# A hybrid decoder layer on eight cores: order of loads, statistics and transposes in the first FFN, down groups, and reload of x

## The diff under test

Seven things change. Only the code for the first FFN of the first sequence gets its own functions for the head.

- The transposes of the first FFN go to banks 4 and 5, and those of tiles 12 to 15 stand among the gate and up steps of block 2.
- GpSimd's first weight load waits for x tile 2; SyncE's loads of x from tile 4 wait for the second up weight, not the third, and go ahead of the constants and lambda vectors. The fourth chunk's gate and up wait for x tile 11, the first down loads for tile 15.
- ScalarE takes the statistics of tiles 4 to 7 behind the third silu of block 0, those of 8 to 11 behind the first and of 12 to 15 behind the third silu of block 1.
- VectorE gets a written-out order for the head.
- The lambda computation goes behind the head.
- The down groups are 6, 4, 6, 6 chunks, before 4, 4, 4, 4, 6.
- The reload of x tile t is issued behind the store of tile t + 8, and the last eight behind all stores, before each behind its own tile's store.

```diff
-GROUPS = [range(0, 4), range(4, 8), range(8, 12), range(12, 16), range(16, 22)]
+GROUPS = [range(0, 6), range(6, 10), range(10, 16), range(16, 22)]
...
-    pt = [[pb[i].bitcast(BF16) for i in two] for two in ((0, 1), (2, 3), (2, 3))]
+    pt = [[pb[i].bitcast(BF16) for i in two] for two in ((4, 5), (2, 3), (2, 3), (0, 1), (2, 3), (2, 3))]
...
@@ SyncE
         for t in range(1, 4):
             sp_x(e, 0, t)
+
+        e.wait_ge(d_wu[NHEAD - 2], 16)
+        for t in range(4, NT):
+            sp_x(e, 0, t)
         for a, b in ((maskb, c_mask), (invf, c_invf)):
...
-        e.wait_ge(d_wu[NHEAD - 1], 16)
-        for t in range(4, NT):
-            sp_x(e, 0, t)
...
             for t in range(NT):
                 e.wait_ge(dve_os, 16 * s + t + 1)
                 e.dma_start(out=y_out[s, t * 128:(t + 1) * 128, :], in_=ostage[:, t % 4, :]).then_inc(d_out[t % 4], 16)
-                if s + 1 < NSEQ:
+                if s + 1 < NSEQ and t >= 8:
+                    sp_x(e, s + 1, t - 8)
+            if s + 1 < NSEQ:
+                for t in range(8, NT):
                     sp_x(e, s + 1, t)
@@ GpSimd
+        if f == 0:
+            e.wait_ge(d_x[2], 16)
         for c in range(NHEAD if f == 0 else NHEAD + 1):
             pool_gate_up(e, f, c)
 
     def pool_ffn_body(e, f):
         if f == 0:
-            e.wait_ge(d_x[7], 16)
+            e.wait_ge(d_x[11], 16)
             pool_gate_up(e, f, NHEAD)
+            e.wait_ge(d_x[NT - 1], 16)
@@ TensorE
+    def pe_first_head(e):
 
         for tq in range(4):
+            if tq < 3:
+                for t in range(4 * tq, 4 * tq + 4):
+                    pe_turn(e, 0, t)
+            pe_hT_block(e, 0, 4 * tq + 3)
+            for c in range(NHEAD):
+                pe_gate_up(e, 0, c, tq)
+                if tq == 2:
+                    for t in ((12,), (13, 14), (15,))[c]:
+                        pe_turn(e, 0, t)
@@ ScalarE
-            if f == 0 and c == 0 and tq < 3:
-                for t in range(4 * tq + 4, 4 * tq + 8):
+            if f == 0 and (c, tq) in ((2, 0), (0, 1), (2, 1)):
+                t0 = 4 + 4 * ((2, 0), (0, 1), (2, 1)).index((c, tq))
+                for t in range(t0, t0 + 4):
                     act_square(e, 0, t)
-                act_root(e, 0, 4 * tq + 4, 4)
+                act_root(e, 0, t0, 4)
+            if f == 0 and (c, tq) == (NHEAD - 1, 3):
+                e.wait_ge(dve_init, 3)
+                e.activation(out=lams[:, 2:4], in_=lams[:, 0:2], func=AF.Exp).then_inc(act_lam, 1)
@@ VectorE
+    def dve_first_head(e):
+        for t in range(5):
+            if t < 4:
+                dve_norm_block(e, 0, t)
+            if t > 0:
+                dve_turn(e, 0, t - 1)
+        for c in range(NHEAD):
+            dve_gate(e, 0, c, 0)
+        for t in range(4, 9):
+            if t < 8:
+                dve_norm_block(e, 0, t)
+            if t > 4:
+                dve_turn(e, 0, t - 1)
+        dve_gate(e, 0, 0, 1)
+        dve_norm_block(e, 0, 8)
+        dve_norm_block(e, 0, 9)
+        dve_gate(e, 0, 1, 1)
+        dve_gate(e, 0, 2, 1)
+        for t in range(8, 12):
+            dve_turn(e, 0, t)
+            if t < 10:
+                dve_norm_block(e, 0, t + 2)
+        dve_norm_block(e, 0, 12)
+        dve_gate(e, 0, 0, 2)
+        dve_norm_block(e, 0, 13)
+        dve_turn(e, 0, 12)
+        dve_norm_block(e, 0, 14)
+        dve_gate(e, 0, 1, 2)
+        dve_turn(e, 0, 13)
+        dve_norm_block(e, 0, 15)
+        dve_turn(e, 0, 14)
+        dve_gate(e, 0, 2, 2)
+        dve_turn(e, 0, 15)
+        for c in range(NHEAD):
+            dve_gate(e, 0, c, 3)
+        dve_lambda(e)
```

More of the change, by code:

```diff
@@ L539, in pe_turn @@
         for dc in range(8):
-            ins = e.transpose(pt[tn % 3][k][:, dc * 128:(dc + 1) * 128], hb[:, k, dc * 128:(dc + 1) * 128], ident[:])
+            ins = e.transpose(pt[tn][k][:, dc * 128:(dc + 1) * 128], hb[:, k, dc * 128:(dc + 1) * 128], ident[:])
         ins.then_inc(pe_tr, 1)
@@ L581, in pe_y_block, with pe_ffn_head @@
             ins.then_inc(pe_down, 1)
-    def pe_ffn_head(e, f, tn, turned):
+    def pe_first_head(e):
         for tq in range(4):
[L586 to L592, removed]
+            if tq < 3:
[7 more added lines that the diff above has]
+                        pe_turn(e, 0, t)
+    def pe_ffn_head(e, f, tn):
+        for tq in range(4):
+            if tq == 0:
                 pe_hT_block(e, tn, NT - 1)
@@ L774, in _ @@
         for s in range(NSEQ):
-            pe_ffn_head(e, 2 * s, 3 * s, 0 if s == 0 else NT)
+            if s == 0:
+                pe_first_head(e)
+            else:
+                pe_ffn_head(e, 2 * s, 3 * s)
             pe_ffn_body(e, 2 * s)
@@ L787, in _ @@
                     pe_turn(e, 3 * s + 2, b - 2)
-            pe_ffn_head(e, 2 * s + 1, 3 * s + 2, NT)
+            pe_ffn_head(e, 2 * s + 1, 3 * s + 2)
             pe_ffn_body(e, 2 * s + 1)
@@ L837, in act_turn @@
         e.wait_ge(pe_tr, tn * 16 + t + 1)
-        e.copy(out=hT[:, :, t * 128:(t + 1) * 128], in_=pt[tn % 3][t % 2].rearrange("p (c t) -> p c t", c=8)).then_inc(act_hT, 1)
+        e.copy(out=hT[:, :, t * 128:(t + 1) * 128], in_=pt[tn][t % 2].rearrange("p (c t) -> p c t", c=8)).then_inc(act_hT, 1)
     def act_final_square(e, s, t):
@@ L968, in _ @@
             act_stat(e, 0, t)
-        e.wait_ge(dve_init, 3)
-        e.activation(out=lams[:, 2:4], in_=lams[:, 0:2], func=AF.Exp).then_inc(act_lam, 1)
         for s in range(NSEQ):
@@ L1011, in dve_turn @@
         e.tensor_copy(out=hT[:, :, t * 128:(t + 1) * 128],
-                      in_=pt[tn % 3][t % 2].rearrange("p (c t) -> p c t", c=8)).then_inc(dve_hT, 1)
+                      in_=pt[tn][t % 2].rearrange("p (c t) -> p c t", c=8)).then_inc(dve_hT, 1)
     def dve_y_block(e, f, g, b):
@@ L1049, in dve_final_part, with dve_ffn_head @@
             dve_final(e, f // 2 - 1, 4 * q + 2 * r + 1)
-    def dve_ffn_head(e, f, tn, turned):
-        for tq in range(4):
[L1053 to L1059, removed]
+    def dve_first_head(e):
[34 more added lines that the diff above has]
+        dve_lambda(e)
+    def dve_ffn_head(e, f):
+        for tq in range(4):
             for c in range(NHEAD):
@@ L1240, in _ @@
         for s in range(NSEQ):
-            dve_ffn_head(e, 2 * s, 3 * s, 0 if s == 0 else NT)
+            if s == 0:
+                dve_first_head(e)
+            else:
+                dve_ffn_head(e, 2 * s)
             dve_ffn_body(e, 2 * s)
@@ L1253, in _ @@
                     dve_norm_block(e, 3 * s + 2, b - 1)
-            dve_ffn_head(e, 2 * s + 1, 3 * s + 2, NT)
+            dve_ffn_head(e, 2 * s + 1)
             dve_ffn_body(e, 2 * s + 1)
```

## The program it belongs to

```python
x = x + 0.5 * swiglu(rmsnorm(x, ffn1_norm), w1_gate, w1_up, w1_down)   # D = 1024, DFF = 2816
h = rmsnorm(x, mix_norm)
p = h @ w_in                     # diff q, k, v | dilated q, k, v
a = differential_attention(...)  # 4 heads, causal, rmsnorm per head
b = dilated_attention(...)       # 8 heads, windows (128,1), (512,4), (2048,16)
x = x + concat(a, b) @ w_out
x = x + 0.5 * swiglu(rmsnorm(x, ffn2_norm), w2_gate, w2_up, w2_down)
y = rmsnorm(x, final_norm)
# swiglu(x) = (silu(x @ gate) * (x @ up)) @ down ; x is (16, 2048, 1024) float32
```

## Where the time went without the edit

| | |
|---|---|
| median of 3 runs | 3018.84 us (3016.2 to 3142.97) |
| the profiled execution's own time | 3014.04 us |
| span of its slowest core (5) | 3012.3 us |
| spans of the 8 cores | 2997.5 to 3012.3 us |
| TensorE matmul busy (PE) | 2843.2 us, 94% |
| VectorE (DVE) busy | 1284.9 us, 43% |
| ScalarE (ACT) busy | 1093.1 us, 36% |
| DMA | 170.48 MB in the queues, mean 57 GB/s |

### Its profile

One profiled execution on the slowest core, in us unless ns is written; L12 is line 12 of the kernel. 1 busy time (PEld: TensorE's weight loads), 2 busy tenths in 40 slices (PEclk: granted clock), 3 DMA queues, 4 the chain that ended last, 5 costly groups with the idle time before them and its releaser, 6 DMA issues.

```text
span 3012.3 us, 54471 instructions; the slowest of 8 cores (2997.5 to 3012.3 us)
## 1 busy us (share of the span) xinstructions
PE 2843.2 (94%) x19216; PEld 1428.3 (47%) x19216; DVE 1284.9 (43%) x2331; ACT 1093.1 (36%) x1726; POOL 209.0 (7%) x364
## 2 busy tenths in 40 slices
PE   5999999888999999999998999999889989999999
PEld 2444444555555444444443444445555554444444
DVE  3443335345343523444354543253544345433335
ACT  3111115577655521111370111166666565111114
POOL 0000010001000000000000000100100010000000
PEclk8899999999999999999999999999999999999999
DMA  7222230211224322222356222301112241122222
GB/s 171 36 43 43 43 57 11 49 24 22 57 59 103 57 56 43 43 36 39 74 174 175 37 30 41 57 29 33 29 30 60 58 111 32 29 42 43 43 36 112
DMA packets 96067, 170.48 MB, mean 57 GB/s; under 512 B 28864, under 2 KB 33088, under 8 KB 95808
## 3 DMA queue, kind: packets, MB, share of 16 engines
q0 software_dynamic: 47232, 86.00, 18.2%
q1 hardware_dynamic: 48576, 81.00, 8.5%
HBM read 215.19 MB, written 25.17 MB: 80 GB/s over the span
## 4 chain that ended last, share of the span: by engine, by line
PE 83%; DVE 5%; issue 4%; ACT 4%; DMA 3%; DVEq 0%; SPq 0%; ACTq 0%
PE pall L558 20%; PE pall L564 19%; PE pall L579 19%; PE pall L629 7%; PE pall L767 4%; PE pall L688 4%; PE pall L634 3%; PE pall L660 2%; PE pall L666 2%; DMA y<-U 2%; PE pall L716 1%; PE pall L540 1%; ACT U L910 1%; DVE junk L1176 1%; DVE U L1181 1%
## 5 line engine op out<-in xcount | busy, mean ns | idle before, releaser
L878 ACT ACTIVATE U<-pall 128x512 f32<-128x512 f32 x352 | 210.1, 598 | 1426.0 <-PE pall L558 1414.4
L558 PE MATMUL pall<-hT,U 128*128 128x512 bf16 x2816 | 676.7, 384 | 9.1 <-ACT hT L838 4.6
L564 PE MATMUL pall<-hT,U 128*128 128x512 bf16 x2816 | 672.6, 382 | 7.4 <-DVE U L1032 7.4
L1032 DVE TENSOR_TENSOR U<-U,pall 128x512 bf16<-128x512 f32 x352 | 241.4, 687 | 962.4 <-PE pall L564 933.5
L579 PE MATMUL pall<-U 128*128 128x512 bf16 x2816 | 619.7, 380 | 5.8 <-DVE x_sb L1023 5.8
L1023 DVE SCALAR_TENSOR_TENSOR x_sb<-pall,x_sb 128x512 f32<-128x512 f32 x640 | 439.4, 690 | 118.4 <-DVE x_sb L1023 62.4
L910 ACT ACTIVATE U<-pall 128x1024 bf16<-128x1024 f32 (+1 forms) x472 | 422.7, 933 | 146.9 <-PE pall L666 78.1
L564 PEld LDWEIGHTS pall<-hT,U 128*128 128x128 bf16 x2816 | 277.6, 99 | 347.5 <-issue 21.3
L558 PEld LDWEIGHTS pall<-hT,U 128*128 128x128 bf16 x2816 | 277.3, 99 | 347.8 <-issue 22.1
L579 PEld LDWEIGHTS pall<-U 128*128 128x128 bf16 x2816 | 274.3, 98 | 330.6 <-issue 9.7
L1147 DVE TENSOR_TENSOR U<-U,maskb 128x1024 bf16<-128x1024 bf16 (+1 forms) x280 | 143.1, 515 | 279.8 <-ACT U L910 279.6
(11 more groups left out here) (82 smaller groups left out, 1606.4 us busy)
## 6 DMA issues: line engine op xcount, KB each, us to landing
U<-ffn_gate POOLq DMA_DIRECT2D x88, 256.0 KB, 4.5
U<-ffn_up POOLq DMA_DIRECT2D x88, 256.0 KB, 5.7
U<-ffn_down POOLq DMA_DIRECT2D x88, 256.0 KB, 6.3
x_sb<-x SPq DMA_DIRECT2D x32, 512.0 KB, 12.2
y<-U SPq DMA_DIRECT2D x32, 512.0 KB, 3.7
U<-w_in POOLq DMA_DIRECT2D x48, 256.0 KB, 5.8
U<-U SPq DMA_DIRECT2D x128, 64.0 KB, 2.0
x_sb<-v_turn SPq DMA_DIRECT2D x16, 512.0 KB, 4.6
```

The lines of the kernel that those rows point to most:

```text
L558: ins = e.matmul(pb[k], lhsT=wg_r[c % 4][:, dc * 128:(dc + 1) * 128], rhs=hT[:, dc, ts], start=dc == 0, stop=dc == 7)
L564: ins = e.matmul(pb[2 + k], lhsT=wu_r[c % 4][:, dc * 128:(dc + 1) * 128], rhs=hT[:, dc, ts], start=dc == 0, stop=dc == 7)
L878: e.activation(out=sg[:, k, :], in_=pb[k], func=AF.Silu).then_inc(act_silu, 1)
L1032: e.tensor_tensor(out=aT[:, c % 8, tq * 512:(tq + 1) * 512], in0=sg[:, k, :], in1=pb[2 + k], op=ALU.mult).then_inc(dve_aT, 1)
```

## Timing with the edit

New time over old: 0.9931, so faster.

The changed kernel takes 3000.32 us (median), against 3018.84 us before: 18.5 us less. The ratio is 0.9931, 95% interval 0.9917 to 0.9946, which is 16 to 25 us. Some executions of either kernel ran some per cent longer, with a lower granted clock on the cores of one die or both; the ratios leave these out.

The account below looks back on a forecast made before the run. The prediction took TensorE's matmul stream (94% of the span) to bound the kernel. The head's 18 us, taken as 17, plus 11 us at the second sequence's start and 0 for the down groups gave 28 us: 2990 us, range 2976 to 3004.

Parts of the forecast that it names:

- Block 0: First column block of the first FFN's head: with weights held until x tile 2, it starts near 19 us, 8 us earlier.
- Block 1: Second column block of the head: wins nothing more and loses some 3 us, its squares standing behind the third silu.
- Block 2: Third column block of the head: has its statistics early and finds half of its blocks normed, about 5 us won.
- Block 3: Last column block of the head: transposed inside the block before, so its gap of about 8 us goes.
- Second sequence's start: Second sequence's first FFN: a later first down group, fewer reloads of x among stores and the clock win 11 us.
- 5.8 us that TensorE waits at the first down group: Second sequence's start: this wait, put down to the reloaded x, goes as the group comes two chunks later; 5.8 us.
- 3.7 us (half of its 7.4 us for VectorE's products): Second sequence's start: half of TensorE's 7.4 us loss behind VectorE goes, stores being free of reloads for half the tiles.
- 1.5 us for the clock: Second sequence's start: a further gain of 1.5 us counted for the clock.
- Down groups: Down product in groups of 6, 4, 6, 6: matmuls unchanged, fewer VectorE additions, which don't bound; gain 0.
- The feared stall of weights behind a full down ring: Next gate and up weights queue behind the down group's end, eight times 4 us; if the head wins nothing, near 3040 us.

## Review

### Why the prediction held, and which terms were off

**The main cause.** The changed kernel is 18.5 us faster (3018.84 to 3000.32 us) because TensorE idles less and gets a higher clock at the starts of the two sequences: 12.5 us in the first FFN, where weights no longer delay x and the norms and transposes of the last column block run inside the block before, and 6.2 us in the first FFN of the second sequence, where half of the reloads of x no longer stand among the stores of y. Each stage was shown alone: the changes to the head (the first three chunks of the first FFN, walked column block by column block) by themselves measured 3005.87 against 3018.77 us (ratio 0.996, interval 0.994 to 0.9979); moving the reload alone brought the second sequence's stage from 485.7 to 479.8 us, with no core overlapping.

**Idle time and clock.** Both can be read, as medians of the eight cores. In the first FFN TensorE's waits fell from 44.2 to 35.7 us, 8.5 of the 12.5 us, and the granted clock in the 100 us from the first gate matmul rose from 0.83 to 0.88. In the second sequence's stage, over the first 100 us, the waits fell from 12.7 to 9.3 us and the clock rose from 0.935 to 0.96. 100 us times 0.05 and 0.025 are 5 and 2.5 us, a rough estimate of what the clock gave; with the waits that makes 13.5 and 5.9 us, near the 12.5 and 6.2 us. No run changed the clock alone.

**The sum.** 28 us were forecast, 2990 us with a range of 2976 to 3004 us. The direction and the range held, the latter by 3.7 us at its slow end, and the gain was forecast half as large again as it was (28 against 18.5 us). Two terms rested on a wrong mechanism, 5 us in the head and 5.8 us in the second sequence; they brought 0.6 us and nothing, and the range was wide enough to cover that.

**Block 0, forecast 8 us, measured 6.0.** With the weights held until the third x tile (x tile 2), the first gate matmul was to come near 19 us. The mechanism was right: the weights took the DMA from x. Without the wait that keeps them back, the changed kernel's first gate matmul comes at 26.3 us instead of 20.0 and the kernel takes 3005.19 us. The forecast let ScalarE's four statistics set the pace, at about 2 us each. They take 1.8 us each (12.61 to 14.38 us for one), but in the changed kernel's slowest core ScalarE still waited 4.72 us for the second x tile, until 12.6 us, with no weights in flight yet.

**Block 1, forecast a loss of 3 us, measured 3.5.** Right: the squares for its statistics now stood behind the third silu of block 0, and block 1 came 28.3 us behind block 0 where it had come 24.7 us behind.

**Block 2, forecast a gain of 5 us, measured 0.6 (a step that failed).** The prediction said that its statistics would be early and half of its tiles normed. They were not: the code takes them behind the first silu of block 1, where the kernel before had them too. That silu came only at 54.41 us, four squares, a table load and the root lasted to 61.7 us, and TensorE ended its block at about 62.2 us. So four norms, two gate products and four copies stood one behind the other in VectorE, from 61.9 to 71.2 us. ScalarE had idled 12.7 us just ahead of that silu. With the four squares and their root moved into that idle stretch, block 2 started 2.9 us sooner behind block 1, and the first FFN ended 3.6 us earlier, at 519.6 us.

**Block 3, forecast 8 us, measured 7.3,** and 2.1 us more by the end of the stage. It was to be transposed inside block 2, and the trace shows that; no run took this out alone. The 2.1 us fit the clock: before, block 3 began at the low clock after a gap that is now gone, with 3.31 us for its first eight matmuls against 1.89 us after, and the granted clock in its first 25 us rose from 0.905 to 1.00 (medians of the cores).

**Second sequence's start, forecast 11 us, measured 6.2 (the other step that failed).** The forecast added three terms: 5.8 us that TensorE waits at the first down group, 3.7 us (half of its 7.4 us for VectorE's products) and 1.5 us for the clock. It had the 5.8 us come from the reloaded x, and so vanish with the larger group. That reading of the trace was wrong: in the kernel before no core shows VectorE waiting for a reloaded x tile; it came to the down sums late because it still had the last stores of y to wait for. With the groups changed alone the wait at the down group went, and the stage did not get shorter (487.8 against 485.7 us): TensorE's waits for VectorE were 12.2 us at the products alone, where they had been 11.2 us at the two places together (medians of the cores). The stall had moved. The other two terms, 5.2 us together, are close to what the reload brought alone, 5.9 us; TensorE's waits for VectorE fell by 3.4 us. The 1.5 us for the clock had no trace or run behind them; the 2.5 us above are what the granted clocks give. What counts is VectorE's own wait for stores, 24.5 us before and 14.3 us after in the slowest cores. With all sixteen reloads behind the stores it is 6.8 us, the stage falls by a further 9.3 us to 470.2 us, and the kernel takes 2987.55 us (ratio to before 0.9902, interval 0.9878 to 0.9926).

**Down groups, forecast 0, measured 0.** Changed alone they gave a ratio of 1.0, interval 0.9978 to 1.0021, and VectorE's additions fell from 640 to 512 without a stage of TensorE becoming shorter. The feared stall of weights behind a full down ring (4 us, eight times) did not come: the second and the last FFN kept 471 and 466 us.

### What to carry to other kernels

When one engine works through a queue in order and another waits for it, the place of the wait says little about its cause: moving a consumer later shifts the stall, and only taking away what holds the first engine removes it. Look at the DMA's order as at an engine's: transfers that nobody needs soon belong behind those that somebody waits for, at the start (x ahead of weights) and at a turn-over (stores ahead of reloads). And when work is placed behind an instruction of a stage, ask when that instruction really runs; a long idle stretch just ahead of it is the better place.

### What the runs showed of the hardware

A transfer's latency here depended on what else was in flight, on other queues too. The DMA issues of 1535 to 1610 us (KB each, median us from issue to landing), first before, where y and x come from SyncE and weights from GpSimd:

```profile
y<-U SPq DMA_DIRECT2D x15, 512.0 KB, 9.7
...
U<-ffn_gate POOLq DMA_DIRECT2D x3, 256.0 KB, 15.3
```

then with all reloads behind the stores:

```profile
y<-U SPq DMA_DIRECT2D x16, 512.0 KB, 5.8
...
U<-ffn_gate POOLq DMA_DIRECT2D x3, 256.0 KB, 10.9
```

Over the whole of the kernel before, the medians of the same two are 3.7 and 4.5 us. The Trainium skill says in "DMA: Bandwidth & Descriptors", section "Issuing engines are not separate DMA queues", that transfers started by different engines run on the same 16 DMA engines and interleave. The traces agree: with weights on GpSimd's queue beside x on SyncE's queue, ScalarE took up the second x tile at 16.47 us in place of 12.61 us (slowest cores), and the first gate matmul came 6.3 us later.

TensorE's clock fell in the head. The number ahead of the last two in each row is the granted clock, first before, then after (slowest cores):

```profile
40.00:60.00 20.00, 12.62 (x62) 6.38 (x61) 9.33 (x11) 6.36 (x11) 0.00 (x0) 0.66 0.91 215
60.00:80.00 20.00, 13.79 (x66) 6.84 (x65) 8.64 (x10) 6.44 (x11) 0.00 (x0) 0.67 0.00 1
80.00:100.00 20.00, 14.20 (x75) 7.27 (x73) 9.33 (x11) 7.72 (x14) 0.00 (x0) 0.76 0.07 26
...
40.00:60.00 20.00, 14.26 (x70) 7.45 (x72) 8.14 (x9) 6.89 (x13) 3.18 (x6) 0.65 0.85 232
60.00:80.00 20.00, 13.46 (x81) 7.06 (x80) 12.66 (x15) 12.75 (x20) 0.00 (x0) 0.83 0.10 18
80.00:100.00 20.00, 18.53 (x103) 9.00 (x104) 7.79 (x15) 3.40 (x5) 4.24 (x8) 1.00 0.47 83
```

In the changed kernel TensorE had idled 7.48 us ahead of the transposes of block 1 and then done four of them with gaps between. The first gate matmuls of blocks 0 to 2 began at the lower level, 1.2 GHz: eight of block 0 took 3.57 us, against 1.89 us for eight at 2.4 GHz, and seven recorded ones of blocks 1 and 2 took 3.21 and 2.92 us. Block 3, which now has no such gap ahead of it, began at 1.89 us for eight. The Trainium skill names these two levels in "TensorE: Matmul & The Clock Gate", section "What's actually happening"; the trace agrees (1.89 times as long).
